# Two of six modulation sections in the opening, the others beside later stages; modulation weights in whole-row chunks; tokens' norm and most constants moved beside

## The diff under test

Block 0's modulation is cut in two: sections 0 and 1 are computed in the opening from 8 chunks, sections 2 to 5 (16 chunks) go with those of blocks 1 and 2 beside HGRN2: 12 chunks in the gates, 12 in the states, 40 in the outputs. A chunk is now 256 whole rows' 1024 columns of one section (4 KB runs in HBM), four chunks to a section, summed in PSUM over the four; a section is turned and copied out once, where before a sum of four parts followed each chunk. The first phase waits for the identity and the first 128 rows of vectors only. The tokens' norm goes beside the modulation. The other constants are issued by SyncE behind the opening's chunks, and what is made of them goes beside the first projection. The vectors are put in another order, and the staging areas of the constants lie elsewhere. A second affine phase, for sections 2 to 5, comes behind HGRN2.

```diff
-def project(K, name, n_chunks, outs, product, drain, engine=lambda c, o: "v", banks=8):
+def project(K, name, n_chunks, outs, product, drain, engine=lambda c, o: "v", banks=8, beside=None):
...
             for c in range(n_chunks):
+                if beside and c == beside["at"]:
+                    beside["tensor"](pe)
...
 def load_constants(K, A, C):
...
-    with K.phase("constants") as block:
+    K.rest = rest
+    with K.phase("first vectors") as block:
         @block.sync
         def _(sp):
+            for dst, src in first[0::2]:
+                sp.dma_start(dst, src).then_inc(first_loaded, 16)
             K.feed(sp, 0)
-            for dst, src in small_loads[0::2]:
-                sp.dma_start(dst, src).then_inc(small, 16)
-
-            sp.wait_ge(small, 16 * len(small_loads))
+            sp.wait_ge(first_loaded, 16 * len(first))
 
         @block.scalar
         def _(act):
-            for dst, src in small_loads[1::2]:
-                act.dma_start(dst, src).then_inc(small, 16)
+            for dst, src in first[1::2]:
+                act.dma_start(dst, src).then_inc(first_loaded, 16)
+            for t in range(4):
+                source = A["ctx"][0] if t in CTX else A["x"][0]
+                act.dma_start(K.X[:, t, :], source[(t % 2) * P:(t % 2) * P + P, :]).then_inc(K.x_loaded[t], 16)
...
+def other_constants(K):
...
+    def tensor(pe):
+        pe.wait_ge(K.rest_loaded, 16 * len(K.rest))
+        for t in range(1, tiles):
...
+    return {"at": 3, "tensor": tensor, "vector": vector, "scalar": scalar}
...
     def rows(self, pe, c):
...
-        for j in range(2):
+        for a in range(2):
+            k = 2 * (c % 4) + a
             for g in range(4):
-                ins = pe.matmul(K.PS[32 * g:32 * g + 32, bank, 0:256], K.CS[:, 2 * g + j, :], w[:, 2 * g + j, :],
-                                start=j == 0, stop=j == 1, skip_group_check=True)
+                ins = pe.matmul(K.PS[32 * g:32 * g + 32, self.bank(u), 0:256], K.CS[:, k, :],
+                                w[:, a, 256 * g:256 * g + 256], start=k == 0, stop=k == KT - 1,
+                                skip_group_check=True)
...
+def opening(K):
+
+    M = Modulation(K, [(0, 0), (0, 1)], (0, 1))
...
+    with K.phase("modulation; norm of the tokens") as block:
         @block.sync
         def _(sp):
             K.feed(sp, M.n)
+            for dst, src in K.rest:
+                sp.dma_start(dst, src).then_inc(K.rest_loaded, 16)
 
         @block.tensor
         def _(pe):
             for c in range(M.n):
                 M.rows(pe, c)
-                if c:
-                    M.turn(pe, c - 1)
-            M.turn(pe, M.n - 1)
+                if c == 5:
+                    M.turn(pe, 0)
+            M.turn(pe, 1)
...
-    project(K, "differential q, k, v", 6, 4, product, drain, engine=lambda c, o: "va"[o % 2])
+    project(K, "differential q, k, v", 6, 4, product, drain, engine=lambda c, o: "va"[o % 2], banks=7,
+            beside=other_constants(K))
...
+    MG = Modulation(K, sections[0:3], (4, 5, 6))
     with K.phase("gates") as block:
+        @block.sync
+        def _(sp):
+            K.feed(sp, MG.n)
+
+        @block.tensor
+        def _(pe):
+            for c in range(MG.n):
+                MG.rows(pe, c)
+                if c % 4 == 3 and c > 4:
+                    MG.turn(pe, c // 4 - 1)
+            MG.turn(pe, 2)
...
-    MS = Modulation(K, jobs[:16], (4, 5, 6))
+    MS = Modulation(K, sections[3:6], (4, 5, 6))
...
-    M = Modulation(K, jobs[16:], (3, 4, 5))
+    M = Modulation(K, sections[6:], (3, 4, 5))
+    share = lambda n: range(M.n * n // R, M.n * (n + 1) // R)
...
+        def sections_of(layer, sections):
+            return [ada[layer][256 * c:256 * c + 256, D * i:D * i + D].rearrange("(k p) n -> p k n", p=P)
+                    for i in sections for c in range(4)]
+
+        K.chunks = sections_of(0, (0, 1))
         K.chunks += [columns(A["even_w_in"][0], c) for c in (*range(10, 16), *range(10))]
-        K.chunks += [columns(w, c) for w in (A["ada_w"][1], A["w_ada_2"][0]) for c in range(24)]
+        K.chunks += sections_of(0, range(2, 6)) + sections_of(1, range(6)) + sections_of(2, range(6))
...
-            first_modulation(K)
-            modulation(K, 0, "ada_b0", "mix0", "ffn0")
-            modulated(K, 0, all_tiles, HT)
+            opening(K)
+            modulation(K, 0, "ada_b0", ("mix0", "ffn0"), (0, 2))
+            modulated(K, 0, all_tiles, HT, normed=True)
...
             hgrn2(K, HT, YT)
+            modulation(K, 0, "ada_b0", ("mix0", "ffn0"), (2, 6))
```

More of the change, by code:

```diff
@@ L164, in drains @@
                 c, o = j // outs, j % outs
+                if beside and j == beside["at"] * outs:
+                    beside["vector" if which == "v" else "scalar"](eng)
                 if engine(c, o) == which:
@@ L182, in load_constants @@
 def load_constants(K, A, C):
[L184 to L196, removed]
+    first_loaded = K.ctx.enter_context(K.nc.semaphore("first_vectors_loaded"))
+    K.rest_loaded = K.ctx.enter_context(K.nc.semaphore("constants_loaded"))
+    K.x_loaded = [K.ctx.enter_context(K.nc.semaphore(f"tokens_{t}_loaded")) for t in range(4)]
+    first, rest = [(K.IDENT[:, :], C["c_ident"])], []
+    load = lambda dst, src: rest.append((dst, src))
     K.columns_at = {}
@@ L205, in load_constants @@
             m = min(n - done, P - at)
-            load(K.VROW[at:at + m, tile, :], src[done:done + m, :])
+            (rest if tile else first).append((K.VROW[at:at + m, tile, :], src[done:done + m, :]))
             done += m
@@ L209, in load_constants @@
     K.n_rows = row
-    load(K.X[:, 0:2, :], A["ctx"][0].rearrange("(t p) d -> p t d", p=P))
-    load(K.X[:, 2:4, :], A["x"][0].rearrange("(t p) d -> p t d", p=P))
+    load(K.MASKS32, C["c_masks"])
+    load(K.ROPE[:, :, :], C["c_rope"].rearrange("(t p) n -> p t n", p=P))
+    load(K.BAND32, C["c_band"].rearrange("(t p) n -> p t n", p=P))
+    load(K.CAUSAL32, C["c_causal"])
+    load(K.STRICT[:, :], C["c_strict"])
+    load(K.BEFORE[:, :], C["c_before"])
+    load(K.IOTA[:, :], C["c_iota"].partition_broadcast(P))
+    load(K.INV[:, :], C["c_inv"].partition_broadcast(P))
     load(K.DLAM[:, :], A["diff_lambda"].rearrange("a b c -> (a b c)").partition_broadcast(P))
@@ L242, in _ @@
             v.memset(K.CS[:, :, :], 0.0)
-    tiles = -(-K.n_rows // P)
-    with K.phase("vectors to columns") as block:
+    loads, ready = K.counted("vectors_transposed"), K.counted("vectors_ready")
+    with K.phase("first vectors to columns; silu of the conditioning vectors") as block:
         @block.tensor
         def _(pe):
[L248 to L251, removed]
+            pe.transpose(K.PS[:, 0, 0:P], K.VROW[:, 0, :], K.IDENT[:, :]).then_inc(loads.sem, loads.up())
@@ L253, in _ @@
         @block.vector
         def _(v):
[L255 to L258, removed]
             v.wait_ge(loads.sem, loads.at(1))
-            v.tensor_copy(K.COL[:, 0:K.n_rows], K.PS[:, 0, 0:K.n_rows])
-    less, exps = K.counted("logits_ready"), K.counted("exponentials_ready")
-    with K.phase("silu of the conditioning vectors, lambda, lower bounds") as block:
+            v.tensor_copy(K.COL[:, 0:P], K.PS[:, 0, 0:P]).then_inc(ready.sem, ready.up())
@@ L264, in _ @@
         @block.scalar
         def _(act):
+            act.wait_ge(ready.sem, ready.at(1))
             for i, name in enumerate(("c", "c_ctx", "c_2")):
                 act.activation(K.CS[:, :, i], K.col(name, KT), ACT.Silu)
[L269 to L309, removed]
@@ new lines, in other_constants, with scalar, vector @@
+def other_constants(K):
+    loads, own = K.counted("vectors_transposed"), K.counted("vector_step")
+    less, exps = K.counted("logits_ready"), K.counted("exponentials_ready")
+    tiles = -(-K.n_rows // P)
+    def tensor(pe):
+        pe.wait_ge(K.rest_loaded, 16 * len(K.rest))
+        for t in range(1, tiles):
+            n = min(P, K.n_rows - t * P)
+            ins = pe.transpose(K.PS[:, 7, t * P:t * P + n], K.VROW[0:n, t, :], K.IDENT[0:n, 0:n])
+        ins.then_inc(loads.sem, loads.up())
+    def scalar(act):
+        act.wait_ge(less.sem, less.at(1))
+        act.activation(K.DL[:, 0:2], K.DL[:, 0:2], ACT.Exp).then_inc(exps.sem, exps.up())
+        act.wait_ge(less.sem, less.at(2))
+        act.activation(K.LB[:, 0:3, :], K.LB[:, 0:3, :], ACT.Exp).then_inc(exps.sem, exps.up())
+    def vector(v):
+        v.wait_ge(K.rest_loaded, 16 * len(K.rest))
+        pairs = K.DLAM[:, :].rearrange("p (a b c) -> p a b c", a=2, b=2)
+        dots = K.DL[:, 128:256].rearrange("p (a b) -> p a b", a=2)
+        v.tensor_tensor(dots, pairs[:, :, 0, :], pairs[:, :, 1, :], ALU.mult).then_inc(own.sem, own.up())
+        v.wait_ge(own.sem, own.last())
+        v.tensor_reduce(K.DL[:, 0:2], dots, AX.X, ALU.add).then_inc(less.sem, less.up())
+        lb = K.col("lb", 24).rearrange("p (l n) -> p l n", l=3)
```

(189 more changed lines are left out.)

38 lines of the change are left out of this document (21 added, 17 removed).

## What the kernel has to compute

```python
mod = (jax.nn.silu(c) @ w_ada + b_ada)[:, None, :]
mod_c = (jax.nn.silu(c_ctx) @ w_ada + b_ada)[None, None, :]
sh1, sc1, g1, sh2, sc2, g2 = jnp.split(mod, 6, axis=-1)
...
h = rms_norm(x, norm_mix_g[layer]) * (1.0 + sc1) + sh1
hc = rms_norm(xc, norm_mix_g[layer]) * (1.0 + csc1) + csh1
...
y, yc = even_layer_mixer(h, hc, even_w_in[j], even_w_out[j], lower_bounds[layer], ...)
...
x = x + g1 * y
h2 = rms_norm(x, norm_ffn_g[layer]) * (1.0 + sc2) + sh2
```

## The kernel as it stood

| what | us |
|---|---|
| time, median of 3 runs (lowest, highest) | 2709.87 (2704.43, 2712.33) |
| the profiled execution's own time | 2704.68 |
| its span | 2702.9 |
| first phase: constants loaded | 0 to 41.1 |
| columns, silu, lambda, lower bounds | 41.1 to 48.6 |
| modulation of block 0, 24 chunks, 329 GB/s | 48.6 to 113.4 |
| affine factors and norm (TensorE idle) | 113.4 to 130.8 |
| turn of the tokens | 130.8 to 137.5 |
| differential attention's projection | from 137.5 |
| HGRN2 projections | 304.7 to 444.3 |
| gates (TensorE idle) | 444.3 to 467.1 |
| HGRN2 states, with 16 modulation chunks, 292 GB/s | 467.1 to 509.0 |
| HGRN2 outputs, with 32 modulation chunks, 288 GB/s | 520.2 to 638.2 |

### Its profile

The page is one execution under the profiler, slowest core; times in us unless marked ns, Lnnn a source line. Parts: engine busy times, 40 slices in busy tenths (PEclk is TensorE's granted clock), DMA queues, the critical chain, the costliest instruction groups (busy, mean ns, idle before and its releaser), DMA issues. The chain is left out here.

```text
span 2702.9 us, 32194 instructions
## 1 busy us (share of the span) xinstructions
PE 2042.5 (76%) x13067; PEld 1116.0 (41%) x13067; DVE 701.6 (26%) x1890; ACT 427.0 (16%) x806; POOL 81.8 (3%) x87
## 2 busy tenths in 40 slices
PE   2596796676869999999767968777777373558885
PEld 1285455455743333332255653222222262445543
DVE  0106303586311101011224631000000316441112
ACT  0203201362101000000022510000000112211111
POOL 0000000000000000000100000000000000001111
PEclk9698898998969999999987989999999686669998
DMA  7911021983249999999910028999999520129996
GB/s 235 294 63 32 27 72 57 329 286 134 81 168 383 372 405 373 410 376 410 381 64 32 1 79 357 421 421 420 421 420 419 194 90 1 62 83 412 399 402 260
DMA packets 233615, 665.45 MB, mean 246 GB/s; under 512 B 19918, under 2 KB 137459, under 8 KB 196598
## 3 DMA queue, kind: packets, MB, share of 16 engines
q1 hardware_dynamic: 216036, 625.40, 60.8%
q0 software_dynamic: 10944, 23.09, 2.3%
q10 hardware_dynamic: 6482, 14.80, 1.5%
HBM read 653.78 MB, written 26.23 MB: 252 GB/s over the span
## 5 line engine op out<-in xcount | busy, mean ns | idle before, releaser
L2007 PE MATMUL PS<-ring,AREA 128*64 128x512 f32 x1792 | 418.2, 609 | 124.3 <-DMA ring<-moe_w_down_in 38.7
L1748 PE MATMUL PS<-ring,AREA 128*32 128x512 f32 x4608 | 508.5, 597 | 0.4 <-DMA ring<-moe_w_up_in 0.3
L132 PE MATMUL PS<-ring,AREA 128*128 128x256 f32 (+2 forms) x1496 | 331.4, 384 | 10.0 <-PEq L88 10.0
L132 PEld LDWEIGHTS PS<-ring,AREA 128*128 128x128 f32 x1496 | 285.9, 192 | 54.5 <-issue 17.1
L2007 PEld LDWEIGHTS PS<-ring,AREA 128*64 128x64 f32 x1792 | 143.1, 139 | 362.7 <-issue 347.5
L1748 PEld LDWEIGHTS PS<-ring,AREA 128*32 128x32 f32 x4608 | 144.7, 110 | 326.7 <-issue 319.5
L485 PE MATMUL PS<-IDENT,AREA 128*128 128x128 f32 (+1 forms) x286 | 58.6, 394 | 176.7 <-PEq L88 176.7
L2020 PE MATMUL PS<-ring,AREA 128*64 128x256 f32 x1024 | 121.6, 392 | 20.4 <-DMA ring<-w_gate_in 13.5
L132 PE MATMUL PS<-AREA 128*64 128x128 f32 (+5 forms) x616 | 125.1, 364 | 5.9 <-ACT AREA L722 3.1
L132 PE MATMUL PS<-AREA,ring 128*128 128x512 f32 (+1 forms) x336 | 118.6, 517 | 14.3 <-PEq L88 14.3
L485 PEld LDWEIGHTS PS<-IDENT,AREA 128*128 128x128 f32 (+1 forms) x286 | 53.6, 210 | 182.0 <-issue 181.5
(11 more groups left out here) (325 smaller groups left out, 1692.7 us busy)
## 6 DMA issues: line engine op xcount, KB each, us to landing
ring<-moe_w_gate_in SPq DMA_DIRECT2D x128, 1024.0 KB, 8.6
ring<-moe_w_up_in SPq DMA_DIRECT2D x128, 1024.0 KB, 10.0
ring<-moe_w_down_in SPq DMA_DIRECT2D x128, 1024.0 KB, 8.7
ring<-ada_w_in SPq DMA_DIRECT2D x48, 1024.0 KB, 11.8
ring<-w_gate_in SPq DMA_DIRECT2D x32, 1024.0 KB, 9.9
ring<-w_up_in SPq DMA_DIRECT2D x32, 1024.0 KB, 10.4
ring<-w_down_in SPq DMA_DIRECT2D x32, 1024.0 KB, 10.2
ring<-w_ada_in SPq DMA_DIRECT2D x24, 1024.0 KB, 6.8
```

The source lines that it names most:

```text
L132: ins = pe.matmul(out, left, right, start=first and i == 0, stop=last and i == len(pairs) - 1, skip_group_check=True)
L1748: ins = pe.matmul(K.PS[32 * j:32 * j + 32, bank, :], left[:, k, b * P + 32 * j:b * P + 32 * j + 32], w[i // 2][:, i % 2, half * 512:half * ...
L2007: ins = pe.matmul(K.PS[i * C:i * C + C, first_bank + half, :], left[:, (2 * c + k) * P + i * C:(2 * c + k) * P + i * C + C], pair[i][:, k, ...
```

## Expected

The prediction took the kernel's opening to be bound by issue and transfer, not arithmetic. An opening 63 us shorter and a net of about +1 us behind it gave 2648 us, range 2630 to 2668.

## Timing with the edit

Run time went down by 2.9%.

The changed kernel takes 2632.62 us, the median of 4 runs (2628.89 to 2638.27), against 2711.1 us before (4 runs, 2704.43 to 2713.99): a ratio of 0.9712, with a 95% interval of 0.9696 to 0.9728, or 78.5 us less. The profiled execution is the longest of its four, 2638.27 us with a span of 2636.5 us, while the one of before took 2704.68 us, as little as the shortest of its four; the two traces therefore lie only 66.4 us apart. Up to the output projection behind HGRN2 the traces differ by 75.3 us (664.59 to 589.32 us); what follows there is the same work, and it took 8.9 us longer in this one execution.

What follows compares the result with a forecast made beforehand.

Steps and rivals of the forecast that it cites:

- The opening: First stage, ended by SyncE's last load: the tokens' turn starts at 67.5 us instead of 130.8, 63 us less.
- Six whole-row chunks: Opening's first phase: SyncE issues six chunks of 4 KB rows in 10 us instead of 19; phase end 13.
- columns and silu: Opening, between the first phase's end and the modulation: 5 us, so the modulation starts near 18 us.
- SyncE's last chunk: Opening: two more chunks, then six projection chunks at 2.95 us each, keep SyncE busy to about 39 us.
- The small loads: Opening's tail: the other small loads, all on SyncE, take 25 us more, to 64, and alone hold the phase.
- affine steps and barriers: End of the opening, before the tokens' turn: they add 3.5 us.
- The gates: HGRN2's gates take 12 chunks; six are there, six must land, so 2 to 4 us more.
- the states stage: HGRN2's states take 12 chunks instead of 16, so a little less time.
- the net behind the opening: Gates, states, outputs and second affine phase taken together: about +1 us.
- The outputs: HGRN2's outputs take 40 chunks instead of 32 but drop 22 small reductions: 2 to 4 us less.
- The second affine phase: Added affine phase behind HGRN2: costs 2.5 us.
- The path to a slower kernel: Small-load tail 50 us, 16 moved chunks 3 us each: 88 saved against 98, giving 2720 us; slower 0.02.

## Review

### Why the prediction held, and which of its terms were off

**The outcome.** The kernel took 2632.62 us where 2648 was predicted. That lies 2.6 us above the lower end of the range of 2630 to 2668; the gain was 78.5 us (95% interval of the ratio 0.9696 to 0.9728) where about 62 had been forecast.

**The main cause** is that 16 of the opening's 24 modulation chunks went beside later stages, where they cost next to nothing. With all six sections put back into the opening alone, the kernel took 2674.98 us, 42.4 us more. In the opening little else runs, so each chunk costs its full transfer, 2.56 us for 1.1 to 1.9 us of arithmetic; in HGRN2's gates DMA moved 46 GB/s before and 383 after. From the gates on the same comparison gives +5.6 us in the gates, -8.7 in the states, which have four chunks fewer, +0.9 in the outputs and +2.5 for the second affine phase: the moved chunks cost 0.3 us in sum. The other 36 us come from what that kernel keeps: a first phase that ends at 8.9 us instead of 41.1, the norm beside the modulation, and longer runs in HBM. In the traces 25.1 of them lie before the tokens' turn and 9.0 in the states. No run undoes the first phase or the norm alone. From the affine factors' start to the tokens' turn it was 11.0 us with the norm there and 2.5 with the norm moved (all 24 chunks in the opening), so by the traces the norm is worth some 8.5 us. Undone alone, the long runs cost 26.3 us (2658.94), but 11.5 of that lie in the gates, where the split had put 12 chunks; the two gains overlap and don't simply add.

**The opening** was forecast to end 63 us earlier; the tokens' turn started 67.0 us earlier, at 63.8 instead of 67.5. The mechanism held: a phase ends when SyncE has issued its last load, and with the small loads issued one phase later the turn started 20.3 us sooner and the kernel took 2612.14 us. Its terms were off in both directions, and that the sum came within 3.7 us is in part luck. Six whole-row chunks were put at 10 us of issue and took 5.4, and columns and silu at 5 us and took about 2, so the modulation started at 11 us and not at 18: 7 us gained. From there to SyncE's last chunk 21 us were forecast, and it took 30.4, to 41.4 us instead of 39: 9.4 us lost. The forecast had counted SyncE's issues alone, 2.95 us a projection chunk. In the trace SyncE first waited for TensorE to free slots of the ring: it issued the seventh and eighth modulation chunk at 13.15 and 18.07 us and the first two projection chunks at 20.64 and 23.20, each right behind the products that freed the slot. The second and third projection chunk then held it for 4.2 and 5.1 us, and only the last three went at 2.95 us each. The small loads were put at 25 us and took 20.3, and affine steps and barriers at 3.5 us and took 2.1.

**Attention and the projections** were left out of the forecast and took 1.8 us more; 0.9 of it lies between the tokens' turn and the first projection.

The Trainium skill, page "DMA: Bandwidth & Descriptors", section "Issuing engines are not separate DMA queues", says that starting loads from several engines saves only the sequencer's time to initiate them, which is usually small beside the transfer. In this trace that time is what counts: 38 small loads held one queue, and the phase with it, for 20.3 us; the largest of them is of 512 KB.

**The gates** were forecast at 2 to 4 us more for 12 chunks and took 5.6 us more. The waits for loads lasted to the last chunk, and its turn, copy and placement came behind. With 8 chunks there instead of 12 they took 0.3 us more than before the change.

**The step that was mis-sized is the states stage.** The prediction had it "a little less" for 12 chunks instead of 16; it fell from 53.1 to 35.35 us, 17.8 us, and that is why the net behind the opening was -8.3 us and not +1. I had looked only at the number of chunks. With 16 chunks in whole rows and whole sections, and the gates empty as before, the stage took 44.1 us: 9.0 us of the fall are not the number. Of these, 6.1 are the idle time behind the last chunk, 11.2 to 5.1 us. In the kernel before SyncE was still issuing the next phase's chunks then, to 515.27 us, and that phase's work began at 515.76: the wait that the prediction named for the opening, a phase that ends only with SyncE's last load, held this stage too, and the prediction didn't look for it here. That tail is the run length: with the same whole sections in 1 KB runs, and 12 chunks, it was 12.9 us against 5.2, while the steps themselves took 27.3 us in both. The remaining 2.9 us are the steps: 8.1 us of waits for VectorE to sum each chunk and free a bank are gone, and 4.3 us of waits for loads and 2.1 us of waits for VectorE's keys have come. The other 8.7 us are the four chunks fewer.

The same page of the Trainium skill, section "Why small descriptors are slow (HBM only)", gives a fixed cost of about 3 cycles for each packet that moves 32 bytes a beat. An estimate from that page, with a run as a packet: 35 cycles for 1 KB and 131 for 4 KB, so 1 KB runs should be 7% slower. In the two tails, where DMA ran at its full share, the rates were 348 and 411 GB/s, 18% apart: the direction agrees, and the measured size is more than twice the estimate.

**The outputs** were forecast at 2 to 4 us less and took 0.5 us less. The forecast dropped 22 small reductions; in fact 32 of them gave way to 20 small copies on VectorE, two for each section, and VectorE's busy time in the stage fell by only 0.9 us. That 8 chunks more cost nothing there was right.

**The second affine phase** was put at 2.5 us and cost 2.6 up to the output projection.

**The path to a slower kernel** had the small loads take 50 us and each moved chunk 3 us. Neither came: the loads took 20.3 us, and the 16 moved chunks cost 0.3 us in sum from the gates on.

### What to carry to other kernels

Work whose input comes from HBM and whose result is needed late should not stand in an opening where nothing runs beside it; look for a stage with low GB/s and put it there. Where phases end with a barrier of all engines, read the issue queue's last row before each barrier, in every stage: loads that nobody needs yet can hold the phase, and moving their issue one phase on was worth 20.5 us here. When work is moved between stages, cost each stage by its waits as well as by its number of chunks: a bank freed once per four chunks instead of once per chunk, and 4 KB instead of 1 KB runs, gave 9.0 us in one stage that the count didn't show, 6.1 of them in its last wait.

### What the runs showed of the hardware

How long SyncE was held by issuing chunks depended on their runs. In the changed kernel six chunks of 1 MB in 4 KB runs were issued in 5.4 us, from 3.0 to 8.4 us, though the sixth chunk's products waited for it until 26.32 us. SyncE's row in the window from 3 to 9 us:

```profile
3.00 5.39 SPq L106 DMA_DIRECT2D ring<-ada_w_in  x6
```

The same bytes in 1 KB runs held SyncE until about 21 us. So in these kernels long runs let the issuing engine go far ahead of the transfer, and short ones bound it to the transfer's pace.

The six projection chunks behind them are of 1 KB runs in both kernels. They took SyncE 20.75 us in the changed kernel, 3.46 us each, but they were not alike. The first took 0.37 us and left SyncE waiting for a slot of the ring. The second and third, issued behind the 4 KB loads still under way, took 4.2 and 5.1 us. The last three went from 32.53 to 41.39 us, 2.95 us each, which is the pace of the kernel before (8.85 us for three).

The rate depended on the runs as well. Where TensorE was idle behind the states and DMA ran at its full share, 1 KB runs moved 348 GB/s, as one load of 1 MB or as two of 512 KB a chunk, and 4 KB runs 411 GB/s.
